# Retention's values and gate of a head as one product of seven quarter products

## What was changed

For each head the two token tiles of `hn`, halved along the contraction (a11, a12 for the first tile, a21, a22 for the second), and the four half weights (values: b11, b21; gate: b12, b22) are taken as one 2 x 2 by 2 x 2 block product. It is computed with seven block products (four float32 products of 128 x 512 each) in place of eight, by sums and differences of the operands. The four sums of `hn` are made once; four sums of weight halves (each 128 x 2048) are made per head on VectorE, one in place over the gate's weights and two in buffers that held q and k. Results are accumulated in three PSUM banks; ScalarE copies three intermediate states out and VectorE adds the copies to other banks to give values and gate. The y of a head is now computed one head later, its turn two heads later, and the last ones between the products with `w_sb_out`. The values' chunk of a head is released by a VectorE sum, the gate's chunk by the last product that reads it.

```diff
@@ -222,6 +222,9 @@
         hnT = shaped(mem[:, at_h2:at_h2 + KD * LK], KD, LK)
         rest = Region(at_h2 + KD * LK, at_rows - at_h2 - KD * LK)
         Lm, aTm = rest.take(TOK), rest.take(2, TOK)
+        x_sums = [shaped(shared[:, 4096 + CW * i:4096 + CW * i + CW], 4, P) for i in range(3)] + [tail.take(4, P)]
+        w_diff, w_sum = shaped(flat(qR), 4, CW), shaped(flat(kR)[:, 0:4 * CW], 4, CW)
+        m1_copy, u2_copy, u4_copy = mem[:, at_h2 + KD * LK:at_h2 + KD * LK + CW], flat(hnrow)[:, D:D + CW], flat(hnrow)[:, D + CW:2 * D]
         late = Region(at_rows, 3 * D + KD * TOK)
         consts2 = late.take(CC_N)
         K2 = {n: consts2[:, o:o + w] for n, (o, w) in CC.items()}
...
@@ -306,6 +309,13 @@
             return w[:, :, i * n:(i + 1) * n]
 
         wide_chunk = (KD, CW)
+
+        def combined(what, h=0):
+
+            if what == "S" or h == 0 and what != "T4":
+                return 1 + ("S", "T3", "T2", "T1").index(what)
+            return 5 + 4 * h + (0 if what == "T4" else ("T3", "T1", "T2").index(what) - 3)
+
         for name, i, first, value in (("sq", 0, 12, 4), ("sk", 0, 14, 8), ("sv", 0, 16, 11), ("sq", 1, 12, 15), ("sk", 1, 14, 19),
                                       ("sv", 1, 16, 22), ("ga", 0, 18, 26), ("ga", 1, 18, 30), ("gb", 0, 20, 34), ("gb", 1, 20, 38)):
             stream(name, i, cols(w2, first + i), wide_chunk, "unit_psum", value)
@@ -314,8 +324,8 @@
         for i in range(2):
             stream("rk", i, cols(w2, 2 + i), wide_chunk, "rqk_psum", RH + 2 * i + 2)
         for h in range(RH):
-            stream("rv", h, cols(w2, 4 + h), wide_chunk, "v_psum", h + 1)
-            stream("rg", h, cols(w2, 8 + h), wide_chunk, "rg_psum", h + 1)
+            stream("rv", h, cols(w2, 4 + h), wide_chunk, "combined", combined("T4", h))
+            stream("rg", h, cols(w2, 8 + h), wide_chunk, "prod_psum", 8 * h + 7)
         for i in range(2):
             stream("so", i, cols(w_so, i), wide_chunk, "so_psum", i + 1)
         for j in range(4):
@@ -756,24 +766,32 @@
                 a.activation(yrT[:, 4 * h:4 * h + 4, P * t:P * t + P], shaped(PS[:, yrT_bank(k), :], 4, P),
                              ACT.Copy).then_inc(S["yrT_evac"], 1)
 
-            for n in range(RH + 1):
-                if n < RH:
-                    a.wait_ge(S["v_psum"], n + 1)
-                    for t in range(TT):
-                        a.activation(vbuf[:, n % 2, t, :], PS[:, t, :], ACT.Copy)
-                    a.activation(vmbuf[:, n % 2, :], PS[:, 2, :], ACT.Copy).then_inc(S["v_evac"], 1)
-                if n >= 1:
-                    turned_y(n - 1, 0)
-                if n < RH:
-                    a.wait_ge(S["rg_psum"], n + 1)
-                    a.activation(yr[:, n % 2].rearrange("p t n -> p (t n)"), flat(PS[:, 3:5, :]), ACT.Silu)\
-                        .then_inc(S["rg_silu"], 1)
-                if n >= 1:
-                    turned_y(n - 1, 1)
-                if n == RH - 1:
-                    a.wait_ge(S["unit_evac0"], N_UNITS // 2)
-                    a.wait_ge(S["unit_evac1"], N_UNITS // 2)
-                    a.activation(flat(gates), flat(gates), ACT.Sigmoid).then_inc(S["gates_sig"], 1)
+            def product_copy(dst, bank, value):
+
+                a.wait_ge(S["prod_psum"], value)
+                a.activation(dst, PS[:, bank, :], ACT.Copy).then_inc(S["prod_copied"], 1)
+
+            for h in range(RH):
+                if h >= 1:
+                    a.wait_ge(S["prod_added"], 3 * h)
+                product_copy(m1_copy, 0, 8 * h + 1)
+                product_copy(vmbuf[:, h % 2, :], 3, 8 * h + 3)
+                if h >= 2:
+                    turned_y(h - 2, 0)
+                product_copy(u2_copy, 0, 8 * h + 4)
+                if h >= 2:
+                    turned_y(h - 2, 1)
+                product_copy(u4_copy, 0, 8 * h + 6)
+                a.wait_ge(S["prod_added"], 3 * h + 2)
+                a.activation(yr[:, h % 2, 1, :], yr[:, h % 2, 1, :], ACT.Silu)
+                a.wait_ge(S["prod_psum"], 8 * h + 7)
+                a.activation(yr[:, h % 2, 0, :], PS[:, 0, :], ACT.Silu).then_inc(S["rg_silu"], 1)
+            a.wait_ge(S["unit_evac0"], N_UNITS // 2)
+            a.wait_ge(S["unit_evac1"], N_UNITS // 2)
+            a.activation(flat(gates), flat(gates), ACT.Sigmoid).then_inc(S["gates_sig"], 1)
+            for h in (2, 3):
+                for t in range(TT):
+                    turned_y(h, t)
 
             def whole_square(src, col, done):
@@ -1201,6 +1219,16 @@
             for u in range(FIRST_STEP + 3 * N_STEPS, N_UNITS):
                 unit_out(u)
 
+            v.wait_ge(S["vals_psum"], 4)
+            (a11, a21), (a12, a22) = [[hnT[:, k:k + 4, META + P * t:META + P * t + P] for t in range(TT)] for k in (0, 4)]
+            s1, s2, s4, s3 = x_sums
+            v.tensor_tensor(s1, a21, a22, ALU.add)
+            v.tensor_tensor(s3, a11, a21, ALU.subtract)
+            v.drain()
+            v.tensor_tensor(s2, s1, a11, ALU.subtract)
+            v.drain()
+            v.tensor_tensor(s4, a12, s2, ALU.subtract).then_inc(S["combined"], 1)
+
             for n in range(2 * RH):
                 h, w = n % RH, TOK if n < RH else LK
                 dst = qR if n < RH else kR
@@ -1222,7 +1250,8 @@
                 v.tensor_tensor(sT[:, h, :], PS[:, 4 + h % 2, 0:DIAG], K2["decay"][:, DIAG * h:DIAG * h + DIAG], ALU.mult)
                 v.tensor_tensor(sTm[:, h, :], PS[:, 6 + h % 2, 0:TOK],
                                 K2["decay_meta"][:, TOK * h:TOK * h + TOK], ALU.mult).then_inc(S["rs_ready"], 1)
-            for h in range(RH):
+            def normed_y(h):
+
                 v.wait_ge(S["y_psum"], h + 1)
                 for t in range(TT):
                     v.bn_stats(bn[:, t, :], PS[:, 5 + t, :])
@@ -1238,6 +1267,51 @@
                 v.drain()
                 yh = yr[:, h % 2].rearrange("p t n -> p (t n)")
                 v.tensor_tensor(yh, yh, gn_tmp, ALU.mult).then_inc(S["yr_ready"], 1)
+
+            def weight_diff(h):
+
+                chunk2_landed(v, "rv", h)
+                chunk2_landed(v, "rg", h)
+                if h:
+                    v.wait_ge(S["prod_psum"], 8 * (h - 1) + 5)
+                b12, b22 = chunk2("rg", h)[:, 0:4, :], chunk2("rg", h)[:, 4:8, :]
+                v.tensor_tensor(w_diff, b22, b12, ALU.subtract).then_inc(S["combined"], 1)
+                v.drain()
+
+            def weight_first(h):
+
+                b12 = chunk2("rg", h)[:, 0:4, :]
+                v.tensor_tensor(b12, b12, chunk2("rv", h)[:, 0:4, :], ALU.subtract).then_inc(S["combined"], 1)
+
+            def weight_sum(h):
+
+                if h:
+                    v.wait_ge(S["prod_psum"], 8 * h)
+                v.tensor_tensor(w_sum, w_diff, chunk2("rv", h)[:, 0:4, :], ALU.add).then_inc(S["combined"], 1)
+
+            def product_added(h, copy, bank, dst, copied, value):
+
+                v.wait_ge(S["prod_copied"], 4 * h + copied)
+                v.wait_ge(S["prod_psum"], 8 * h + value)
+                v.tensor_tensor(dst, copy, PS[:, bank, :], ALU.add).then_inc(S["prod_added"], 1)
+
+            weight_diff(0)
+            weight_sum(0)
+            weight_first(0)
+            for h in range(RH):
+                product_added(h, m1_copy, 1, vbuf[:, h % 2, 0, :], 1, 2)
+                v.wait_ge(S["prod_psum"], 8 * h + 4)
+                v.tensor_tensor(w_sum, chunk2("rv", h)[:, 4:8, :], w_sum, ALU.subtract).then_inc(S["combined"], 1)
+                product_added(h, u4_copy, 2, yr[:, h % 2, 1, :], 4, 5)
+                if h + 1 < RH:
+                    weight_diff(h + 1)
+                    weight_first(h + 1)
+                if h >= 1:
+                    normed_y(h - 1)
+                product_added(h, u2_copy, 2, vbuf[:, h % 2, 1, :], 3, 8)
+                if h + 1 < RH:
+                    weight_sum(h + 1)
+            normed_y(RH - 1)
 
 
             v.wait_ge(S["gates_sig"], 1)
@@ -1785,34 +1859,63 @@
                     pe.wait_ge(S["yrT_evac"], k)
                 transposes(yrT_bank(k), [yr[:, h % 2, t, P * b:P * b + P] for b in range(4)]).then_inc(S["yrT_psum"], 1)
 
-            pe.wait_ge(S["rs_ready"], RH)
-            for h in range(RH):
-                if h >= 1:
-                    pe.wait_ge(S["v_evac"], h)
-                chunk2_landed(pe, "rv", h)
-                w = chunk2("rv", h)
-                for t in range(TT):
-                    rows_of(t, w, lambda c: hnT[:, c, META + P * t:META + P * t + P], CW)
-                for cc in range(2):
-                    for gg in range(4):
-                        last = mm(PS[32 * gg:32 * gg + 32, 2, :], hnT[:, 2 * gg + cc, 0:32], w[:, 2 * gg + cc, :],
-                                  start=cc == 0, stop=cc == 1, skip_group_check=True)
-                last.then_inc(S["v_psum"], 1)
-                if h >= 1:
-                    ret_T(h - 1, 0)
-                    pe.wait_ge(S["rg_silu"], h)
```

(65 more changed lines are left out.)

## The program it belongs to

```python
RET_HEADS = 4
RET_DK = D_MODEL // RET_HEADS
RET_DV = 2 * RET_DK
...
def head_groupnorm(y):
    mu = jnp.mean(y, axis=-1, keepdims=True)
    var = jnp.mean(jnp.square(y - mu), axis=-1, keepdims=True)
    return (y - mu) * lax.rsqrt(var + GN_EPS)
...
def hybrid_mixer(hn, w_in, w_ret_out, w_sb_out, w_out):
    proj = hn @ w_in
    rq, rk, rv, rg, sq, sk, sv, ga, gb = jnp.split(proj, list(np.cumsum(PROJ_SPLIT)[:-1]), axis=-1)
    ...
    y_ret = head_groupnorm(retention_chunkwise(q_r, k_r, heads(rv, RET_HEADS)))
    y_ret = (jax.nn.silu(rg.astype(jnp.float32)) * merge_heads(y_ret)).astype(dtype) @ w_ret_out
    y_sb = merge_heads(stick_breaking(heads(sq, SB_HEADS), heads(sk, SB_HEADS), heads(sv, SB_HEADS)))
    y_sb = y_sb.astype(dtype) @ w_sb_out
    merged = jax.nn.sigmoid(ga) * y_ret + jax.nn.sigmoid(gb) * y_sb
    return merged @ w_out
```

## Where the time went without the edit

| what | value |
|---|---|
| time, median of 3 runs (lowest, highest) | 1636.22 us (1635.77, 1638.15) |
| the profiled execution's own time | 1632.48 us |
| span of the profiled execution | 1630.7 us |
| PE busy | 1325.3 us (81%) |
| DVE busy | 306.1 us (19%) |
| ACT busy | 160.5 us (10%) |
| mean DMA rate over the span | 274 GB/s |

### One profiled run, no edit

The page is one execution under the profiler, slowest core; times in us unless marked ns, Lnnn a source line. Parts: engine busy times, 40 slices in busy tenths (PEclk is TensorE's granted clock), DMA queues, the critical chain, the costliest instruction groups (busy, mean ns, idle before and its releaser), DMA issues.

```text
span 1630.7 us, 25505 instructions
## 1 busy us (share of the span) xinstructions
PE 1325.3 (81%) x11484; PEld 895.3 (55%) x11484; DVE 306.1 (19%) x745; ACT 160.5 (10%) x322; POOL 40.1 (2%) x84
## 2 busy tenths in 40 slices
PE   5996967665565656665655999999999999999998
PEld 4784555333333333333334676888444686888843
DVE  2335241111111111111113022323111101100001
ACT  4113100000000000000001032200001100100000
POOL 1201000000000000000001000000000000000000
PEclk9999999888888898888888999999999999999999
DMA  9949589999999999999999332234223443444441
GB/s 370 383 168 330 219 366 431 432 429 432 432 428 431 433 429 430 432 430 430 432 429 401 106 131 99 102 133 155 103 103 105 153 154 104 158 153 155 155 155 51
DMA packets 86583, 447.31 MB, mean 274 GB/s; under 512 B 3916, under 2 KB 35824, under 8 KB 72064
## 3 DMA queue, kind: packets, MB, share of 16 engines
q1 hardware_dynamic: 84256, 441.20, 67.8%
q10 hardware_dynamic: 1008, 3.74, 0.6%
q0 software_dynamic: 1264, 1.55, 0.4%
HBM read 445.41 MB, written 1.06 MB: 274 GB/s over the span
## 4 chain that ended last, share of the span: by engine, by line
issue 86%; PE 9%; DMA 2%; DVE 1%; POOL 1%; POOLq 0%; ACT 0%; DVEq 0%; SPq 0%
PE PS L1398 3%; PE PS L1384 2%; DMA mem<-in_w_mod 2%; PE PS L1467 2%; PE PS L1331 1%; DVE mem L893 0%; PE PS L1323 0%; PE PS L1569 0%; PE PS L1528 0%; ACT mem L625 0%; DVE mem L903 0%; PE PS L1407 0%; DVE mem L934 0%; PE PS L1437 0%; POOL mem L521 0%
## 5 line engine op out<-in xcount | busy, mean ns | idle before, releaser
L1569 PE MATMUL PS<-mem 128*32 128x192 f32 x4096 | 183.4, 333 | 109.2 <-DMA mem<-in_w_up 55.2
L1577 PE MATMUL PS<-mem 128*32 128x256 f32 x1536 | 143.3, 549 | 125.8 <-DMA mem<-in_w_down 119.9
L1569 PEld LDWEIGHTS PS<-mem 128*32 128x32 f32 x4096 | 138.4, 112 | 157.5 <-issue 68.9
L1612 PE MATMUL PS<-mem 128*128 128x256 f32 (+1 forms) x768 | 172.7, 385 | 0.8 <-DVE mem L1132 0.8
L1577 PEld LDWEIGHTS PS<-mem 128*32 128x32 f32 x1536 | 63.9, 153 | 197.9 <-DMA mem<-in_w_down 130.4
L1612 PEld LDWEIGHTS PS<-mem 128*128 128x128 f32 x768 | 144.9, 190 | 24.9 <-DVE mem L1132 1.2
L1318 PE MATMUL PS<-mem 128*128 128x512 f32 x320 | 139.4, 593 | 1.0 <-DVE mem L1223 1.0
L1882 PE MATMUL PS<-mem 128*128 128x256 f32 x640 | 138.3, 379 | 0.0
L1882 PEld LDWEIGHTS PS<-mem 128*128 128x128 f32 x640 | 121.5, 190 | 16.5
L1318 PEld LDWEIGHTS PS<-mem 128*128 128x128 f32 x320 | 60.2, 190 | 75.2 <-issue 73.5
L1887 PE MATMUL PS<-mem 128*128 128x512 f32 x176 | 75.7, 592 | 0.0
(11 more groups left out here) (296 smaller groups left out, 1066.9 us busy)
## 6 DMA issues: line engine op xcount, KB each, us to landing
mem<-in_w_gate SPq DMA_DIRECT2D x32, 3072.0 KB, 38.0
mem<-in_w_up SPq DMA_DIRECT2D x32, 3072.0 KB, 40.9
mem<-in_w_down SPq DMA_DIRECT2D x32, 3072.0 KB, 38.7
mem<-in_w_in SPq DMA_DIRECT2D x26, 2048.0 KB, 8.6
mem<-in_w_mod SPq DMA_DIRECT2D x12, 2048.0 KB, 16.7
mem<-in_w_ffn_in SPq DMA_DIRECT2D x22, 1024.0 KB, 6.8
mem<-in_w_ffn_out SPq DMA_DIRECT2D x5, 2048.0 KB, 7.9
mem<-in_w_ret_out SPq DMA_DIRECT2D x4, 2048.0 KB, 8.0
```

Source lines behind the costliest of these rows:

```text
L1569: last = mm(PS[32 * gg:32 * gg + 32, 2 * h + 1, 192 * j:192 * j + 192], xTe[:, h, c, :], w[:, o:o + 192], start=c == 0 and j == 0, stop=c ...
L1577: last = mm(PS[32 * gg:32 * gg + 32, 2 * h, 0:256], hTe[:, h, j, :], slots[:, 3 * h + 2, o:o + 256], start=j == 0, stop=j == JE - 1, skip_ ...
L1612: last = mm(PS[:, bank, off:off + n], w[:, c, col:col + P], rhs(c), start=c == 0, stop=c == KD - 1, skip_group_check=True)
```

## On the chip

Run time went down by 0.88%.

| | kernel before | changed kernel |
|---|---|---|
| time, median (lowest, highest) | 1637.2 us (1635.77, 1638.21) | 1622.08 us (1619.96, 1624.08) |
| ratio, 95% interval | | 0.9912 (0.9898 to 0.9927) |
| span of the profiled execution | 1630.7 us | 1620.2 us |
| first score product to first product with `w_ret_out` | 178.24 us | 164.42 us |

What follows compares the result with a forecast made beforehand. The prediction took TensorE to bound the retention stage: 13.9 + 1.0 - 1.5 = 13.4 us off 1636.2 gives 1622.8 us, 8 times in 10 between 1620.5 and 1628.0.

Steps and rivals of the forecast that it cites:

- TensorE bounds the stage, and 13.9 us leave it: Retention stage: seven block products instead of eight take eight instructions of 0.434 us off each head, 13.9 us over four heads.
- 1.0 us more, since the first values product no longer waits for VectorE's decay of the scores: Start of the retention stage: TensorE no longer waits for the last decayed scores before its first product, giving back 1.0 us.
- 1.5 us lost to small waits, above all in the first head: Retention stage: small waits for copies and additions, above all in the first head, may take about 1.5 us.
- VectorE's sums of 2.3 us each stay hidden: VectorE in each head: four weight sums, 9.2 us; busy about 17 of 31 us, the stream hidden behind products.
- Some 4 us of slack between a head's weight sum and the product that reads it: Loop between heads: the third sum ends near 24 us, TensorE asks for it near 28, some 4 us of slack.
- A slower reload and slower sums were priced by waits at three changes of head, beyond 4 us of slack: Head changes: reload and sums twice as long add 8.6 + 9.2 us; three 14 us waits, about 1665 us; slower 0.05.

## Review

### Why the prediction was right

It forecast 1622.8 us, between 1620.5 and 1628.0; measured were 1622.08 us. The main cause of the outcome: four heads times eight TensorE instructions of 0.43 us are gone from a stage in which TensorE, once it had begun with the values, waited for nothing (busy for all of the 120 us from 1145 to 1265 us). The stage, from the first score product to the first product with `w_ret_out`, took 178.24 us before and 164.42 us after. When one of the seven block products was made twice, with everything else as changed, the kernel took 1634.57 us, the time of the kernel before (ratio 0.9997, 0.9985 to 1.0008), and the stage grew by 13.74 us. That the forecast lies only 0.7 us off is in part luck, as whole times of the changed kernel spread from 1619.96 to 1624.08 us; the 13.8 us off the stage, where 13.4 us were forecast, say more.

- **TensorE bounds the stage, and 13.9 us leave it.** Right. One head took 3.43 us less, and the stage 13.8 us less. The forecast put an instruction at 0.434 us (a busy time shared out, with the tail of the last instruction in it); from start to start it is 0.429 us, hence 13.7 us.
- **1.0 us more, since the first values product no longer waits for VectorE's decay of the scores.** Right in mechanism and size: before, TensorE waited 1.01 us there; from the first score product to the first values product 9.92 us pass instead of 11.00 us.
- **1.5 us lost to small waits, above all in the first head.** The right sign and place, a little too much. There is one wait of 0.69 us, in the first head, for a copy by ScalarE; with the seams between products about 1.0 us is lost (13.7 and 1.1 us gained, 13.8 us measured). With one product made twice, so eight in the new order, the stage took 178.16 us, before the change 178.24 us: the early start and the small waits cancel.
- **VectorE's sums of 2.3 us each stay hidden.** Right. They took 2.29 us each, 36.7 us in all, and VectorE was busy for 15.3 of the 31.2 us of a head, where some 17 had been reckoned. With the 16 sums left out the stage kept its length (164.43 us against 164.42 us) and the kernel took 1621.42 us. The Trainium skill, page "VectorE: DVE Perf Modes", section on the TRN2 errata, gives 2291 ns for a float32 `tensor_tensor` of 2048 elements; the trace, with 2286 to 2293 ns, agrees.
- **Some 4 us of slack between a head's weight sum and the product that reads it.** Right: 3.3, 5.6, 4.0 and 4.4 us. Counted from the end of the product that read the weight sum of the head before, the fourth head's sum was ready after about 23 us and asked for after about 28 us, where near 24 and near 28 had been reckoned. The reload of the gate's chunk landed after 7.7 us, where 8.6 us had been assumed. When the weight sum of each head was made 6.9 us later by repeated sums, TensorE waited 10.1 us in all, close to the 10.3 us that the delay leaves beyond that slack.
- **A slower reload and slower sums were priced by waits at three changes of head, beyond 4 us of slack.** This step was incomplete. The delayed sums made TensorE wait in all four heads, the first among them, whose slack of 3.3 us is the smallest; and the first wait, of 3.77 us, was followed by products at half the clock, 2.5 us on top. The delay of 6.9 us per head was enough to give back the whole gain (1635.04 us). By the forecast's own terms (4 us of slack, three waits, 13.4 us to lose) about 8.5 us would have been needed: the margin was thinner.

The span of the two profiled executions differs by 10.5 us only, 3.3 us less than the stage. That lies ahead of the stage. The last products of the experts start at 881.19 us instead of 879.60 us, and the first 128 products with `w_in` behind them took 1.8 us longer. Before, and after the change (start and length first):

```profile
891.82 28.75 PE L1612 MATMUL PS<-mem 128*128 128x256 f32 x128 [0.78 <-DVE mem L1132]
```

```profile
893.42 30.52 PE L1686 MATMUL PS<-mem 128*128 128x256 f32 x128 [0.78 <-DVE mem L1150]
```

At the start of these products the granted clock was 1.00 before (892 to 896 us) and 0.50 after (893 to 897 us). The change touches nothing there, so the length of the stage is the better measure of it than one span against another.

### What to carry to other kernels

Where TensorE runs without gaps and VectorE is nearly idle, a block product by seven products instead of eight takes an eighth of the instructions off the path, if the sums of operands can be made in the shadow of products that need none of them. Check this by the chain and not by busy shares: from the last reader of a buffer over the reload, the sums and whatever else the engine does in order, to the product that waits; here about 4 us of some 28 us were left. To measure such slack, lengthen the hidden work on purpose until TensorE waits, and compare the length of the stage, which repeated to 0.01 us when the sums were left out, rather than whole times, which spread by 4 to 6 us from the lowest to the highest.

### What the runs showed of the hardware

With the weight sum of each head delayed by 6.9 us, one idle stretch of TensorE of 3.77 us, in the first head, brought the granted clock from 1.00 to 0.50 (2.4 to 1.2 GHz), and it stayed there for about 5 us of products; 24 instructions took 13.08 us instead of 10.57 us. Idle stretches of 1.07, 2.89 and 2.41 us later in the same run left it at 1.00 (so from 1172 to 1189, from 1219 to 1223 and from 1253 to 1257 us, which hold them). The Trainium skill, page "TensorE: Matmul & The Clock Gate", Part 1, tells of these two levels and of a clock that follows how busy the engine has been; the trace agrees, with 0.50 and 1.00 in these windows.
